# Attention rounds without the filler matmul, with the copy of the transposed probabilities split over ScalarE and VectorE

**Profile.** One profiled execution on the slowest core, in us unless ns is written; L12 is line 12 of the kernel. 1 busy time (PEld: TensorE's weight loads), 2 busy tenths in 40 slices (PEclk: granted clock), 3 DMA queues, 4 the chain that ended last, 5 costly groups with the idle time before them and its releaser, 6 DMA issues. The chain is left out here.

```text
span 588.2 us, 13491 instructions; the slowest of 8 cores (576.8 to 588.2 us)
## 1 busy us (share of the span) xinstructions
PE 543.0 (92%) x5814; PEld 478.5 (81%) x5814; DVE 249.2 (42%) x732; ACT 159.2 (27%) x417; POOL 101.1 (17%) x218
## 2 busy tenths in 40 slices
PE   0298989999999999999999999999989989999996
PEld 0145767799999999999999999999766875766796
DVE  6999799801024332223331223132465133234332
ACT  0915635510033111111110112222126341112242
POOL 1699993000000110011110100000000000000000
PEclk9998999998898888989889898888999988889899
DMA  7932000079999996646465464555283298999501
GB/s 180 313 138 27 4 2 3 3 188 334 338 260 342 331 337 226 209 143 207 152 174 184 148 208 146 154 177 172 82 281 102 84 318 279 324 334 342 192 3 28
DMA packets 20504, 109.85 MB, mean 187 GB/s; under 512 B 4700, under 2 KB 7465, under 8 KB 8154
## 3 DMA queue, kind: packets, MB, share of 16 engines
q1 hardware_dynamic: 18204, 107.80, 58.1%
q10 hardware_dynamic: 2240, 1.18, 1.2%
HBM read 107.63 MB, written 1.60 MB: 186 GB/s over the span
## 5 line engine op out<-in xcount | busy, mean ns | idle before, releaser
L714 PE MATMUL BK<-Z,W 128*128 128x200 f32 x1088 | 211.0, 361 | 0.6 <-ACT Z L988 0.6
L714 PEld LDWEIGHTS BK<-Z,W 128*128 128x128 f32 x1088 | 208.0, 210 | 1.1 <-issue 0.9
L1149 ACT ACTIVATE CB<-EB,CP 128x202 f32<-128x202 f32 (+1 forms) x88 | 39.3, 494 | 225.0 <-DVE EB L1566 225.0
L1565 DVE TENSOR_TENSOR EB<-BK,RSTD 128x392 f32<-128x392 f32 (+1 forms) x44 | 19.0, 431 | 156.5 <-PE BK L714 156.2
L714 PE MATMUL BK<-AB,W 128*128 128x200 f32 (+1 forms) x544 | 73.3, 308 | 0.6 <-DVE AB L1583 0.6
L714 PEld LDWEIGHTS BK<-AB,W 128*128 128x128 f32 (+1 forms) x544 | 71.6, 181 | 0.8 <-issue 0.8
L1264 DVE SCALAR_TENSOR_TENSOR CB<-EB,CP,CB 128x202 f32<-128x202 f32 (+1 forms) x176 | 58.2, 376 | 26.5 <-ACT CB L1149 25.2
L714 PEld LDWEIGHTS BK<-XG,W 128*64 128x64 f32 x1664 | 58.2, 149 | 10.9 <-issue 10.7
L516 POOL TENSOR_SCALAR TAILS<-EB 128x8 f32<-128x8 f32 x44 | 8.9, 203 | 326.5 <-DVE EB L1566 326.5
L714 PE MATMUL BK<-XG,W 128*64 128x70 f32 x1664 | 60.3, 239 | 2.6 <-issue 2.6
L549 PE MATMUL BK<-UZ 128*128 128x512 f32 x24 | 13.5, 731 | 26.4 <-DMA UZ<-uz 26.4
(11 more groups left out here) (258 smaller groups left out, 599.7 us busy)
## 6 DMA issues: line engine op xcount, KB each, us to landing
W<-wall SPq DMA_DIRECT2D x94, 1024.0 KB, 9.0
XS<-xs SPq DMA_DIRECT2D x2, 1040.0 KB
UZ<-uz SPq DMA_DIRECT2D x1, 2080.0 KB, 21.9
HX<-hx SPq DMA_DIRECT2D x1, 832.0 KB, 24.6
BIAS<-bias_rows SPq DMA_DIRECT2D x4, 194.0 KB
BC<-bmat SPq DMA_DIRECT2D x1, 512.0 KB, 5.5
CC<-cmat SPq DMA_DIRECT2D x1, 512.0 KB, 22.4
PT<-pt SPq DMA_DIRECT2D x1, 400.0 KB, 13.9
```

Of the source, the lines that this page charges most:

```text
L714: last = mm(BK[c:c + n, bank, at0:at0 + nt], w[:, c:c + n], x, start=start, stop=stop, skip_group_check=True)
L1149: A(CB[:, s_, u, v, 0:np_ + 6], EB[:, s_, u, v, 2:np_ + 8], ACT.Identity, bias=CP[:, l, 0, ch:ch + 1], scale=CP[:, l, 3, ch:ch + 1]).then_ ...
L1565: T(EB[:, s_, u, :, 2:2 + np_], bank[:, :, 0:np_], scales(0, np_), M_)
```

**Timings so far.**

- time, median of 3 runs: 590.96 us (590.42 to 592.95)
- the profiled execution's own time: 590.02 us
- its span, slowest core (core 3): 588.2 us
- cores: 576.8 to 588.2 us
- busy in the span: PE 543.0, PEld 478.5, DVE 249.2, ACT 159.2, POOL 101.1 us
- first turning, last values of attention: 442.38 us, 461.51 us
- granted TensorE clock, 450 to 462 us: 1.00
- DMA share, 450 to 462 us and 490 to 520 us: 0.01 and 0.95
- filler, matmul of 408 columns (two instructions): starts 459.40, next turning starts 460.19 us
- turnings of the last three items start: 456.38, 458.28, 460.19 us
- one copy into PTS on ScalarE: 0.263 to 0.282 us

**Reference program.**

```python
s = jnp.einsum('nbtkrd,nbskd->nbkrts', q, k_blk) * (HEAD_DIM ** -0.5)
s = s + bias
s = jnp.where(mask, s, -jnp.inf)
m = jnp.maximum(jnp.max(s, axis=-1, keepdims=True), sink)
pr = jnp.exp(s - m)
w = pr / (jnp.sum(pr, axis=-1, keepdims=True) + jnp.exp(sink - m))
o = jnp.einsum('nbkrts,nbskd->nbtkrd', w, v_blk)
return o.reshape(n, l, N_HEADS * HEAD_DIM) @ w_o
```

**Patch.** The filler ahead of each turning goes. ScalarE makes only the first of the two copies into PTS. The second, of 66 rows and 132 columns (70 and 128 for the sample), is made by VectorE, which waits for ScalarE's copy of the same item first, because the two read one PSUM bank. VectorE does it between the maxima of the next item and the sums of its round. TensorE waits for both copies, by a new semaphore `att_low`.

```diff
@@ turn_probs (TensorE)
                 if n >= 2:
                     pe.wait_ge(sem("att_pt"), n - 1)
-                if n:
-                    warm(1, 4 + n % 2)
+                    pe.wait_ge(sem("att_low"), n - 1)
                 pe.wait_ge(sem("att_probs"), n + 1)
@@ values (TensorE)
                 pe.wait_ge(sem("att_pt"), n + 1)
+                pe.wait_ge(sem("att_low"), n + 1)
@@ take_turned (ScalarE)
-                wide, rows = (P, NT1) if group_of(n) is None else (2 * NP1, NP1)
-                copy(PTS[:, n % 2, 0:wide], BK[:, 4 + n % 2, 0:wide])
-                copy(PTS[0:rows, n % 2, wide:2 * wide], BK[0:rows, 4 + n % 2, wide:2 * wide]).then_inc(sem("att_pt"), 1)
+                wide = P if group_of(n) is None else 2 * NP1
+                copy(PTS[:, n % 2, 0:wide], BK[:, 4 + n % 2, 0:wide]).then_inc(sem("att_pt"), 1)
@@ VectorE
+            def take_low(n):
+
+                dve.wait_ge(sem("att_pt"), n + 1)
+                if n >= 2:
+                    dve.wait_ge(sem("att_out"), n - 1)
+                wide, rows = (P, NT1) if group_of(n) is None else (2 * NP1, NP1)
+                cp(PTS[0:rows, n % 2, wide:2 * wide], BK[0:rows, 4 + n % 2, wide:2 * wide]).then_inc(sem("att_low"), 1)
+
             maxima(0)
             head(2)
             for n in range(ITEMS):
...
                 if n + 1 < ITEMS:
                     maxima(n + 1)
                 if n:
+                    take_low(n - 1)
                     sums_of(n)
+            take_low(ITEMS - 1)
```

**Outcome.** The kernel now needs 1.1% more time.

The changed kernel takes 598.68 us (median of 4 executions, 597.05 to 600.09) against 591.55 us for the kernel before in the same comparison (590.42 to 592.95): ratio 1.0111, 95% interval 1.0077 to 1.0145. It is 1.1% slower, about 7 us. The profiled execution of the changed kernel took 600.09 us, the longest of its four, with a span of 598.3 us on core 7.

What follows compares the result with a forecast made beforehand. The prediction took a loop through VectorE of about 2.5 us a round to bound attention, with the clock held: slightly longer full rounds, longer short rounds and tail gave about +2 us, 592.8 us, range 590.0 to 601.0.

Steps and rivals of the forecast that it cites:

- the side: Whole kernel: forecast slower, about +2 us to 592.8 us; slower by over 0.5% had chance 0.42.
- the likeliest case: Whole kernel: time stays within 0.5% of the kernel before, chance 0.53.
- the sum that gave 592.8 us: Attention: six full rounds grow about 0.1 us, two short ones about 0.6, the tail 0.1 or 0.2.
- TensorE sets the pace before: Attention rounds of 2.38 us: TensorE's own work fills them, about 0.79 us of it filler.
- The second copy on VectorE closes a loop: Attention: VectorE's copy delays the next reciprocal matrix, for which the next turning waits; the filler's gain goes into waiting.
- The loop takes about 2.5 us: Attention, turning to turning: 0.84 us to ScalarE's copy, 0.27, 0.04, 0.25, then 0.85 and 0.2 to 0.3.
- The cost estimated at +2 us: Attention: total growth expected from full rounds, the two short rounds and the tail, about +2 us.
- The clock holds, because the gaps are below 1 us: TensorE in attention: works only some 65% of a round, but gaps below 1 us should keep the clock.
- A single stretch of 1.07 us of work in 3 us: Profile before: a stretch with 1.07 us of work in 3 was followed by a granted clock of 0.57.
- the priced alternative: Attention: clock falls, turning doubles, rounds about 3.3 us, slow projection start, about 601 us; no chance of its own given.
- What attention loses is handed on to the end: After attention: output projection and weight loads start when attention ends, so any gain or loss there reaches the end.

**Why the prediction was right on the side and the range, and wrong on the likeliest case.**

The main cause of the slower kernel is TensorE's clock. Without the filler matmul, and with VectorE's copy standing between one turning of the probabilities and the next, the granted clock falls from 1.00 to 0.50 within the first three rounds of attention on every core and stays there into the output projection. On the slowest core of the changed kernel attention, from its first turning to the projection, grows from 20.40 to 26.86 us, and the whole kernel from 591.55 to 598.68 us. With the filler put back and the split copy kept, on another chip, the clock is 1.00 on all cores throughout attention, attention takes 21.4 us, and the kernel is at 1.0026 of the time before. With the filler in one round alone, on that same chip, the clock falls on every core, attention takes 25.2 us, and the kernel is at 1.0110. That shows the clock to be what costs.

The measured time lies in the forecast range, but the sum that gave 592.8 us did not have the cause: it took the clock as held and the loop as the price. The range reached that far because a fallen clock had been priced beside it.

**TensorE sets the pace before, and its filler is 0.79 us of a round of 2.38 us.** Right. With the filler taken out alone, full rounds at full clock took 1.66 us at the shortest, 0.72 us less.

**The second copy on VectorE closes a loop that takes the filler's time back.** The loop goes from a turning over ScalarE's copy, VectorE's copy and three small operations on VectorE to the next turning. Right as a mechanism: in the changed kernel TensorE waits for the reciprocal matrix in the last rounds, 0.74 us each time, and with the sums made ahead of VectorE's copy, so that the copy stands outside the loop, rounds at full clock took 1.67 us.

**The loop takes about 2.5 us.** Too large. At full clock it measured 2.18 us with half the filler in each round and 2.24 us with the filler in one round alone. The term that was mis-sized is the stretch from the first small operation to the first matmul: 0.85 us to the weight load and 0.2 to 0.3 us from there to the matmul. In the changed kernel it measures 0.82 us in all (465.77 to 466.59 us), of which only 0.03 us lie between the weight load (466.56 us) and the matmul. Before, there are 0.34 us between the two (459.85 to 460.19 us), but the filler was still in TensorE then, so these were time in its queue and not part of the loop. The loop of 2.18 us is made up of 0.94 us from the turning to ScalarE's copy, 0.31 us to VectorE's copy, 0.21 us to the first small operation and 0.72 us to the matmul. At full clock the loop is thus shorter than a full round of before (2.38 us). The cost estimated at +2 us was about +1 us with the full filler kept (attention 21.4 us against 20.4: 0.5 us from the two rounds without scores, 0.4 us from the tail, 0.2 us from the first two rounds), and nothing on the one core that kept its clock with half the filler (20.3 us).

**The clock holds, because the gaps are below 1 us.** This is the step that failed. A single stretch of 1.07 us of work in 3 us ahead of a fallen clock had been read as if only long gaps did it. Nor did the forecast loop of 2.5 us keep all gaps below 1 us: next to the 1.1 us that turning and values take in a round without scores (458.28 to 459.39 us before) it leaves about 1.4 us. In the changed kernel the longest wait ahead of the fall was 0.81 us, and with that one filled by a filler in its round the clock still fell, on one core right after the third wait of 0.51 us, at a ratio of 1.0110. What in the work makes it fall, the waits or TensorE's share of busy time, is not separated by any run. The kernel came out at the priced alternative, 601 us forecast for a fallen clock, 598.68 measured. That case had rounds of about 3.3 us; they measured 2.98 us in full rounds and 2.92 in the last ones, since only TensorE's part of the loop doubles (turning to ScalarE's copy from 0.84 to 1.58 us), while the copies and VectorE's operations keep their time (0.31 us from copy to copy, 0.21 us to the first small operation, at either level).

On the low clock the Trainium skill, page "TensorE: Matmul & The Clock Gate", section "What's actually happening", says that the throttled state is the default and activity releases it; the trace agrees, with 0.50 in the thin rounds of attention and 1.00 again in the dense projection. The same page, section "A second HAM failure mode: psum-queue depth-cycling", tells of a kernel whose many small pauses between groups of matmuls made the clock swing; by that the forecast should have leaned to the low clock here. The runs bear it out in that the clock fell with no pause longer than 0.51 us ahead of it, but here it did not swing: it stayed low until the dense matmuls of the projection.

**The two halves of the change are one cause, not two.** The prediction priced them apart. Alone, each costs little: a ratio of 1.0026 for the split, and 1.0021 (0.9996 to 1.0046) for the missing filler. Together they cost 1.0111 on the first chip and 1.0105 on a third, more than the 1.005 of the sum; in attention it is 6.2 us against 1.0 and 0.1. The missing filler alone gives short rounds first and a fallen clock later, 5 to 14 us after the first turning (on one core 18.8 us of attention, on another 23.5). With the loop the short rounds are gone, since each takes about 2.2 us or more, and the clock falls 3 to 6 us after the first turning on every core of both chips. That TensorE's waiting for the loop is what brings the fall forward is inferred from this. At the low clock a round without scores then takes 2.92 us with the loop and 2.14 us without it.

**What attention loses is handed on to the end.** Right. From the start of the second feed-forward part on, the same core takes 99.1 us before and 98.8 us after to the last matmul on the embedding input.

**What to carry to other kernels.**

A matmul that nobody reads can be the cheapest work of a stage: before it is taken out, ask what the engine does in that time, and if the answer is "wait for another engine each round", reckon with a clock that falls even where every wait is below a microsecond. When work is moved to an idle engine, look at where it stands in that engine's order. Without the filler the same copy, standing between two links of the round's loop, made attention some 5 us longer than standing behind them (26.4 against 21.2 us, the earlier fall of the clock included), and behind them it cost under 1 us (21.2 against 20.5 us with the copy on ScalarE, on another chip). And a latency read behind a busy engine holds that engine's queue: the 0.34 us from weight load to matmul behind the filler were 0.03 us where TensorE was waiting.

**What the runs showed of the hardware.**

The moment at which the clock falls is not fixed by the program: with the filler out alone, on two cores of one execution with the same waits (0.41 or 0.42 us and then 0.19 us in the first rounds) it fell some 14 and some 5 us after the first turning, and their attention took 18.8 and 23.5 us. Half the filler, 204 columns in place of 408, held the clock on all cores until the rounds without scores, and on one core through them.

The three chips differ by more than these kernels do. The kernel before took 591.55 us on the first chip, with mean granted clocks of 0.910 to 0.930 in its profiled execution, and 554.68 us on the second, where the cores of the kernel with the split alone had 0.982 to 0.994; on the third it took 554.26 and 554.86 us. The ratio of the changed kernel was 1.0111 on the first chip and 1.0105 on the third.
